# Prompt attention of a hybrid decoder step: one block per slot by residue, a pair's two heads side by side, and the groups merged later

## The diff under test

Tokens of groups 2 and 3 are put in another order, by residue mod 4 (`by_residue`, RES = 4): the four blocks of 128 are the four residue classes. A query with dilation 4 or 16 has all its keys in its own class, so a block of queries meets one block of keys in those groups, with a causal mask (and a mask of every fourth for dilation 16), in place of up to four. The new order is made where q, k and v are written: norm of groups 2 and 3 becomes three instructions (L1209, L1211, L1213), V's copy by ACT becomes three.

The pair's eight jobs become four *slots* s, one block each with both heads. A head's four score blocks (previous and own block of group 1, own block of group 2 and of group 3) fill one bank. The score matmuls (L587, L591) alternate between the heads, which lie on partitions 0 to 63 and 64 to 127. Group 1 has a minimum, a sum and an output accumulator of its own, groups 2 and 3 share another, in residue order. (The sign of q is turned, so a minimum with +1e30 in the mask replaces the maximum.) P times V (L613) has V as the stationary operand and the turned probabilities as the moving one, so its output has channels on partitions, one head on output partitions 0 to 63 and the other on 64 to 127, and is not divided. DVE's finish and the closing transposes of the pair are gone; instead ACT copies the two output banks, and minima and sums (`stat`, 32 columns) are turned once a pair, copied by ACT and stored to DRAM by six DMAs that GpSimd issues (L1599, L1602).

After the last pair one DMA brings these rows back (L1619). In the CGATE stage DVE and ACT make from them two weights for every query and head, and in units 1 to 4 of COUT two matmuls a pair (L777) spread the weights over 128 partitions and three DVE instructions (L1424, L1425, L1427) weigh and add the two outputs.

Besides, `GLU_TAPS` goes from 6 to 8, the other taps are placed by `TAP_SLOTS`, and gate parts stand at other places. The diff, cut to its core:

```diff
-GLU_TAPS = 6
-GATE_PARTS = ((1, 1), (1, 1), (1, 0), (1, 0), (1, 1), (1, 0), (1, 0), (1, 1))
+GLU_TAPS = 8
+GATE_FIRST = 4
+GATE_PARTS = ((2, 2), (2, 1), (2, 1), (1, 1))
+TB_PER_T = 30
+TAP_SLOTS = (3, 3, 3, 4, 4, 4, 5, 5, 3, 3, 3, 3, 3)
...
-            def score(j):
+            def score(s):
+                if s:
+                    pe.wait_ge(exp_done, cnt(16, 4 * s))
+                k0 = max(s - 1, 0) * P
+                n = (s + 1) * P - k0
+                here = slice(s * P, (s + 1) * P)
+                for hh in range(2):
+                    hp = slice(hh * E, (hh + 1) * E)
+                    mm = pe.matmul(ps[:, hh, 2 * P - n:2 * P], qk[hp, 0, here], qk[hp, 3, k0:k0 + n], start=True, stop=True)
+                for g in (1, 2):
+                    for hh in range(2):
+                        hp = slice(hh * E, (hh + 1) * E)
+                        mm = pe.matmul(ps[:, hh, (g + 1) * P:(g + 2) * P], qk[hp, g, here], qk[hp, 3 + g, here], start=True, stop=True)
                 mm.then_inc(scores, 1)
...
+            def turn(s):
+                for hh in range(2):
+                    pe.wait_ge(exp_done, cnt(16, 4 * s + 2 * hh + 2))
                     nb = bank()
+                    for n in range(0 if s else 1, 4):
+                        mm = pe.transpose(ps[:, nb, n * P:(n + 1) * P], probs[:, hh, n * P:(n + 1) * P], ident[:, :])
                     mm.then_inc(tb_full, 1)
...
+            def attend(s):
+                pe.wait_ge(tb_free, cnt(TB_PER_T, tb[0] + 2))
+                here = slice(s * P, (s + 1) * P)
+                for n, kb, g, nb, first, last in ((0, s - 1, 0, 2, True, False), (1, s, 0, 2, s == 0, True),
+                                                  (2, s, 1, 3, True, False), (3, s, 2, 3, False, True)):
...
+                    for hh in range(2):
+                        hp = slice(hh * E, (hh + 1) * E)
+                        mm = pe.matmul(ps[hp, nb, here], v_tok[:, kb, g, hp], probs_t[:, hh, n * P:(n + 1) * P], start=first, stop=last)
...
+            for s in range(NB):
+                turn(s)
+                if s + 1 < NB:
+                    score(s + 1)
+                gate_parts(GATE_PARTS[s][0])
+                mm = attend(s)
+                if s + 1 == NB:
+                    mm.then_inc(o_done, 1)
+                    nb = bank()
+                    pe.transpose(ps[0:32, nb, 0:P], stat[:, :], ident[:, :]).then_inc(tb_full, 1)
+                gate_parts(GATE_PARTS[s][1])
...
+                if 1 <= j <= NB:
...
+                    for y in range(2):
+                        mm = pe.matmul(ps[:, 6 + y, :], head_sel[:, j - 1, :], row_w[:, y, :, :].rearrange("p b c -> p (b c)"), start=True, stop=True)
+                    mm.then_inc(w_spread, 1)
...
+                    act.activation(probs[:, hh, c0:c1], ps[:, hh, c0:c1], ACT.Exp, scale=-1.0, bias=stat[:, col:col + 1],
+                                   accum_out=stat[:, 16 + col:17 + col]).then_inc(exp_done, 1)
...
+                    n, to, rs = 2 * (i % 3), by_residue(qk[:, i, 0:TP]), rstd[:, i % 2, :]
+                    dve.scalar_tensor_tensor(to[:, 0:HT // RES, :], ps[:, n, 0:HT].rearrange("p (j r) -> p j r", r=RES), gain,
+                                             rs[:, 0:HT].rearrange("p (j r) -> p j r", r=RES), ALU.mult, ALU.mult)
...
+                    dve.tensor_tensor_reduce(ps[:, hh, c0:c1], ps[:, hh, c0:c1], mask[:, c0:c1], 1.0,
+                                             HIGHEST, ALU.add, ALU.min, stat[:, col:col + 1]).then_inc(max_done, 1)
...
+                    dve.wait_ge(w_spread, j)
+                    dve.tensor_tensor(near, near, ps[:, 6, :], ALU.mult).then_inc(row_step, 1)
+                    dve.tensor_tensor(away, away, ps[:, 7, :], ALU.mult).then_inc(row_step, 1)
+                    dve.wait_ge(row_step, 7 + 2 * j)
+                    dve.tensor_tensor(near, near, away, ALU.add).then_inc(mixed, 1)
```

More of the change, by code:

```diff
@@ L103, in conv_schedule @@
     cuts, at = [], 0
-    for slot in range(17):
-        n = 2 if slot == 0 else 3
+    for n in TAP_SLOTS:
         cuts.append(taps[at:at + n])
@@ L1211, in _ @@
+            split(U_QKV + PER_T * t2 + 10 + 2, 2 * PER_T, tt)
         @block.vector
```

321 lines of the change are left out of this document (175 added, 146 removed).

## The computation

```python
xn = rmsnorm(x, norm1_g)
q, k, v, glu, gates = jnp.split(xn @ w_in, ...)        # 1024 -> 4608 + 2048 + 2048
q = rmsnorm(q, q_norm_g); k = rmsnorm(k, k_norm_g)     # per head of 64 channels
u = glu_a * jax.nn.sigmoid(glu_b)
...
# per group g: (window, dilation) = (128, 1), (512, 4), (2048, 16)
# the query at t reads keys t - m*d, m = 0 .. window/d, causal
s = q . k * ATTN_SCALE;  s = where(valid, s, -inf)
lse = logsumexp(s);  o = exp(s - lse) @ v
...
alpha = jax.nn.softmax(jnp.stack(attn_lses, axis=0), axis=0)
o = jnp.einsum('gbth,gbthe->bthe', alpha, jnp.stack(attn_outs, axis=0))
a = o @ w_attn_out
c = causal_dwconv(u, conv_w, conv_b)                   # 31 taps, per channel
c = silu(layernorm(c)) @ w_conv_out
h = x + (sigmoid(g_a) * a + sigmoid(g_c) * c) @ w_o
return h + square(relu(rmsnorm(h) @ w_ff1)) @ w_ff2
```

## The kernel as it stood

| | us |
| --- | --- |
| runs | 1189.26, 1176.01, 1184.66 |
| median | 1184.66 |
| span of the profiled execution | 1178.8 |
| TensorE busy in it | 1099.3 (93%) |
| DVE, ACT, POOL busy | 644.7, 533.9, 137.6 |
| gated projections | 33 to 126 |
| four pairs | 126 to 571 |
| CGATE and COUT | 571 to 753 |
| attention's output and the rest | 753 to 1179 |

### One profiled run, no edit

How to read it: one execution, slowest core, us unless ns; L and a number is a source line. 1 busy time by engine, 2 the same in 40 slices (tenths; PEclk the granted TensorE clock), 3 DMA queues, 4 the chain that set the end, 5 groups by cost and what they waited for, 6 DMA issues and landing times.

```text
span 1178.8 us, 22890 instructions
## 1 busy us (share of the span) xinstructions
PE 1099.3 (93%) x8618; PEld 1060.3 (90%) x8618; DVE 644.7 (55%) x1050; ACT 533.9 (45%) x833; POOL 137.6 (12%) x149
## 2 busy tenths in 40 slices
PE   3999999999989999999968679999999999999998
PEld 2999998899869978997958679899999999999998
DVE  4665767756755775768588283555443223443221
ACT  5333485457545754764448213434543113454212
POOL 3000001010110011010454421220000000000000
PEclk9999999999989999999988888999999999999999
DMA  5333784175416541831555643234444444444442
GB/s 164 90 89 113 254 288 142 40 269 179 132 43 235 172 132 64 304 105 28 186 174 165 201 149 121 73 107 135 134 133 135 135 134 142 143 141 134 149 155 63
DMA packets 172215, 169.49 MB, mean 144 GB/s; under 512 B 7194, under 2 KB 161978, under 8 KB 169431
## 3 DMA queue, kind: packets, MB, share of 16 engines
q1 hardware_dynamic: 163271, 138.49, 37.0%
q0 software_dynamic: 8864, 29.95, 7.8%
HBM read 159.12 MB, written 64.79 MB: 190 GB/s over the span
## 4 chain that ended last, share of the span: by engine, by line
PE 71%; DVE 8%; issue 8%; ACT 5%; DMA 5%; SPq 1%; POOL 1%; DVEq 0%; ACTq 0%
PE ps L662 63%; DMA w_raw<-in_w_in_dram 3%; PE ps L599 2%; ACT w_high L948 2%; DVE ps L1184 2%; DMA w_raw<-in_w_conv_out_dram 2%; PE ps L585 2%; ACT probs L921 1%; DVE conv L1120 1%; PE ps L564 1%; DVE w_low L1216 1%; DVE qbuf L1364 1%; DMA chan_rows<-in_norm_g_dram 1%; PE ps L539 1%; PE ps L764 1%
## 5 line engine op out<-in xcount | busy, mean ns | idle before, releaser
L1216 DVE TENSOR_TENSOR w_low<-w_raw,w_high 128x1024 fp32r<-128x1024 f32 x152 | 195.5, 1286 | 333.1 <-ACT w_high L948 333.0
L948 ACT ACTIVATE w_high<-w_raw 128x1024 fp32r<-128x1024 f32 x152 | 161.2, 1060 | 418.8 <-PE ps L662 395.1
L662 PE MATMUL ps<-x_high,w_high 128*128 128x260 f32 x1600 | 331.7, 289 | 5.4 <-issue 3.4
L662 PE MATMUL ps<-x_high,w_low 128*128 128x260 f32 x1600 | 324.1, 284 | 0.0
L662 PE MATMUL ps<-x_low,w_high 128*128 128x260 f32 x1600 | 323.8, 284 | 0.0
L662 PEld LDWEIGHTS ps<-x_high,w_high 128*128 128x128 f32 x1600 | 249.1, 191 | 6.8 <-issue 5.2
L662 PEld LDWEIGHTS ps<-x_low,w_high 128*128 128x128 f32 x1600 | 248.8, 190 | 0.0
L662 PEld LDWEIGHTS ps<-x_high,w_low 128*128 128x128 f32 x1600 | 248.5, 190 | 0.0
L1120 DVE SCALAR_TENSOR_TENSOR conv<-u_in,chan,conv x240 | 168.4, 747 | 9.3 <-DVE conv L1120 5.1
L662 PE MATMUL ps<-hid_high,w_high 128*128 128x260 f32 x512 | 103.6, 284 | 0.0
L662 PE MATMUL ps<-hid_high,w_low 128*128 128x260 f32 x512 | 103.3, 283 | 0.0
(11 more groups left out here) (222 smaller groups left out, 1296.9 us busy)
## 6 DMA issues: line engine op xcount, KB each, us to landing
w_raw<-in_w_in_dram SPq DMA_DIRECT2D x68, 512.0 KB, 4.1
w_raw<-in_w_ff_dram SPq DMA_DIRECT2D x64, 512.0 KB, 4.0
out_dram<-in_cache_v_dram SPq DMA_DIRECT2D x64, 256.0 KB, 5.5
out_dram<-in_cache_k_dram SPq DMA_DIRECT2D x64, 256.0 KB, 4.0
out_dram<-in_cache_k_dram SPq DMA_DIRECT2D x8, 1022.0 KB, 6.8
out_dram<-in_cache_v_dram SPq DMA_DIRECT2D x8, 1022.0 KB, 6.4
kbuf<-in_cache_k_dram POOLq DMA_DIRECT2D x2, 2048.0 KB, 14.3
qbuf<-new_qkv POOLq DMA_DIRECT2D x4, 1024.0 KB, 8.1
```

The lines of the kernel that those rows point to most:

```text
L662: mm = pe.matmul(out[:, h, :], w[:, k, n0:n0 + P], x[:, k0 + k, h * HT:(h + 1) * HT], start=(first and k == 0 and n == 0), stop=(last and ...
L948: act.activation(w_high[a % 2][:, :, :], w_raw[a % 2][:, :, :], ACT.Copy).then_inc(cast_done, 1)
L1216: dve.tensor_tensor(w_low[a % 2][:, :, :], w_raw[a % 2][:, :, :], w_high[a % 2][:, :, :].bitcast(F32), ALU.subtract).then_inc(split_done, 1)
```

## On the chip

Run time went down by 6.2%.

The changed kernel takes 1107.36 us (median of four runs, 1101.71 to 1108.85) against 1182.54 us of before (four runs); the ratio is 0.938, with a 95% interval of 0.9345 to 0.9414. The prediction was 1104 us, with a range of 1086 to 1140.

The account below looks back on a forecast made before the run. TensorE was taken as the bound, attention included. 1178.8 - 98 + 2.4 (norms) + 1.3 (V) + 2.5 (taps) + 2.3 (sums) + 4.5 (merge) + 3.5 (clock) = 1097.3, plus 5.9 (span to median) and about 1 (first score): 1104 us, range 1086 to 1140.

Parts of the forecast that it names:

- The attention stretch: From a pair's second score job to the next pair's first projection: four fall from 182.32 to 84 us, 98 us saved.
- six tenths for two halves at once: Scores and P times V: alternating array halves overlap, taking six tenths of 13.0 us a pair, 5.2 us less.
- Rival 5: Attention slots: what is saved comes back as waits for ACT's copies, no change, 1178 us; chance 0.04.
- Rival 4: Attention: the half clock holds throughout, a stretch takes 52 us, slower at 1227 us; chance 0.05.
- Projections: Norms by residue and V's copy in three pieces delay TensorE: 2.4 us for norms, 1.3 us for V.
- Rival 2: Projections: strided writes at 6.5 ns an element make DVE the bound, 40 us, 1144 us; chance 0.08.
- its variant at half the rate: Projections: strided writes at half rate cost three norms a pair 0.55 us each, 7 us in all, 1111 us.
- Rival 3: Pairs: transfers become the bound, some 8 us a pair come back, 1136 us; chance 0.08.
- Taps: Two of 31 taps move to the gated stage, so the first pair starts with DVE late: 2.5 us (0 to 4).
- its own mark of 15 us: Stage after the pairs: the prediction called itself wrong if this stage grew by more than 15 us.
- 2.3 for the channel sums: End of the last pair: POOL's six statistics stores delay the channel sums and the layer norm's chain by 2.3 us.
- 4.5 for the merge: Convolution's output projection: weighing and adding the two outputs costs 4.5 us, partly covered, between nothing and 16 us.

Follow-up runs that it names:

- e1: Changed kernel with scores and P times V issued all of one head first, then all of the other: 1122.4 us, 0.951 of the kernel before.
- e5: Changed kernel with the two long norm instructions running class by class, writes in steps of 4 bytes, reads of 16: 1107.9 us, 0.9418 of before.
- e7: Changed kernel with six taps in the gated stage in place of eight, four more in each pair's attention slots: 1105.1 us, 0.9352 of before.
- the repeats: The changed kernel run twice more, unchanged, beside the experiments: 1107.0 us and 1106.6 us, 0.9377 and 0.9359 of the kernel before.
- e4: Changed kernel without the merge's work but with its waits (128 and 8 columns in place of 512): 1103.95 us, 0.938 of before.
- e9: Changed kernel with channel sums before stores, merge sum through PSUM, six key products and one value product on DVE: 1092.1 us, 0.9244 of before.
- e10: e9 with only one of eight samples loaded in each of three loads of cached values (results wrong): 1080.0 us, 0.9125 of before.
- e8: Changed kernel with the sampled tokens' six query-key products moved from GpSimd to DVE: 1101.0 us, 0.9363 of before.
- e3: Changed kernel with GpSimd's channel sums ahead of its stores of gates and statistics: 1106.5 us, 0.9359 of before.

## Afterwards

### Why the prediction was right, and where it was not

*The attention stretch* was the mechanism, and its size is right: 84 us predicted, 83.90 measured, 98.4 us saved. The step that was a choice, six tenths for two halves at once, measured 1.07 of 1.93 us for scores and 1.03 of 1.93 us for P times V, 0.55 and 0.53. (The price of 1.88 ns a column comes from a row's duration of 2.41 us; by the difference of two starts it is 2.34 us, so the shares are nearer to 0.57 and 0.55.) That the total agrees to 0.1 us is in part luck: in the second pair the runs over two halves take 7.1 us where 7.8 were put down, and the rest 13.7 us where 13.2 were, the turnings ahead of a score above all (0.97 us for eight, 0.85 put down). The Trainium skill, "TensorEngine Tiling (Array Packing)", Key Properties, has tiles working independently; e1 agrees, since the same matmuls in another order take 1.61 and 1.51 us. What a change of tiling mode costs no run here shows.

*DVE and ACT* stayed ahead: TensorE is idle 0.13 us in the second pair's whole stretch (20.75 and 20.62) and 1.37 us in all four (83.90 and 82.53). Rival 5 falls. Rival 4 falls too, with a granted clock of 1.00, and the 3.5 us put down for the clock were not lost.

*Projections.* The number for DVE was wrong, the sum right: outside the attention stretches the four pairs went from 263.0 to 270.1 us, and the terms for norms, V, taps and the first score add up to 7.2 us. An element took about (0.69-0.15)/260 = 2.1 ns where 1.1 was taken, so that a norm by residue takes 1.54 us and not 1.1; but DVE had the room, and TensorE's waits were 1.7 us for these norms (2.4 predicted) and 1.7 us more for the keys' copies behind V's (1.3). The Trainium skill, "SBUF — State Buffer", Door 1: The DMA port swizzle, gives an access that goes to a new 16-byte line each time a penalty: this trace agrees with a penalty, at about twice the time, and e5 shows the same time for reads in steps of 16 bytes as for writes in steps of 512; that the lines are its reason no run here shows. Rival 2 falls, and so does its variant at half the rate in its price: the rate came, the 7 us didn't. Rival 3, transfers, falls as well: in the pairs no wait of TensorE's ends with a DMA, and ScalarE's waits for weights there are 4.0 us in all, 3.7 before.

*Taps:* 2.5 us predicted, a wait of 1.9 us in the trace, 1.5 us by e7, not resolved.

*The stage after the pairs* is where the prediction failed, by its own mark of 15 us in two of the three recordings: 6.8 us were put down (2.3 for the channel sums, 4.5 for the merge), and it grew by 17.6 (13.9 and 18.5 in the repeats). The merge's 4.5 us agrees with the 2.6 to 7.0 us of e4's third piece, though L777 alone is 9.7 us of TensorE and its wait 13.6: of that wait 9.5 us were left with the cures (e9) and nothing without the loads of values (e10), so most of it belongs to the late weights. The channel sums were late by 3.5 us, but e3 shows that this cost nothing, because the step behind it was later: DVE's chain for the sum of squares, held by GpSimd's products of the sampled tokens (e8: 15.5 to 1.2 us). I had asked who waits for the sums and not what GpSimd does next and what that holds. The products were no news: the adds took 9.4 us before and 9.8 after. Of what the second piece grew (from 31.4 to 37.3 us) the larger part stands in its splits of weights: one was held before (4.29 us, beside 1.23 and 1.28), two are now (4.75 and 4.91). The first product starts 9.7 us after the matmul of the channel sums, where a split meets it, and not 4.4 as before. That it is the stores and the later loads which moved it is argued from the timelines, not shown; e3, with the sums first, did not shorten the piece (38.4 us).

*Why the total fits all the same:* against the sum for the span, 1098.3 us, the stage cost 10.8 us more and the start 1.1, the unlost clock and smaller differences in the pairs and the tail gave 4.4 back, 1105.8 in all; and the 5.9 us put between span and median turned out as 1.6. (In the runs of before that stand beside the experiments a time lies 1.6 to 2.8 us above its own span, so the recorded execution was one of the shorter ones.) So the total is nearer than its parts, by luck.

### What to carry to other kernels

Two heads of 64 channels cost about half when their matmuls alternate between the halves of the array, and the order of issue decides it: write the loop with the half innermost. Before you price work that an engine gains, see what another engine on the same memory does at that time; a wait removed there alone often only shows the next one, so cures are tried together too. Before you put such a wait down to the change, read the same rows in the kernel before. When work is taken off in the middle of a program, ask of the stage behind it which transfers and side computations were hidden by the time that is gone.

### What the runs showed of the hardware

A DVE instruction between SBUF operands stands still while GpSimd computes (5.62 us for a sum that takes 0.69, 8.07 for a split that takes 1.22), and one that has one operand in PSUM does not (0.69 us inside a product of 7.83). The Trainium skill, "SBUF — State Buffer", Who interferes with whom, says the same of instructions with at most one SBUF input, outside DVE's two-port modes; the trace agrees for those with their other input in PSUM. A copy whose one input lies in SBUF (L1374, 520 columns) was held all the same: 2.62 us in the changed kernel, beside a product, and 0.42 us in e8. Whether it ran in such a mode no run shows. Not expected was the size of the remedy: DVE does a product of 128 x 2048 in 2.28 us for which GpSimd takes 4.5 to 4.6, and the three cures that singly gave 0 to 6 us gave 14.5 together with a fourth.

Matmuls of one half do not wait for the last of the other half even where the order changes over only once (1.61 us for scores by head, where one after another would be 1.87 to 1.93).
